# Shorter row rings, a second half tile of scores kept on chip, and turned rows written in place

**Profiler page.** One profiled execution on the slowest core, in us unless ns is written; L12 is line 12 of the kernel. 1 busy time (PEld: TensorE's weight loads), 2 busy tenths in 40 slices (PEclk: granted clock), 3 DMA queues, 4 the chain that ended last, 5 costly groups with the idle time before them and its releaser, 6 DMA issues.

```text
span 3545.2 us, 46072 instructions
## 1 busy us (share of the span) xinstructions
PE 3313.8 (93%) x13367; PEld 2185.9 (62%) x13367; DVE 2890.0 (82%) x6809; ACT 1527.0 (43%) x3467; POOL 2087.5 (59%) x1825
## 2 busy tenths in 40 slices
PE   9999899999999988999799999999979799999987
PEld 7887555544444445767688887888855365556622
DVE  6698764387987977898999899989988798997765
ACT  6335675122442222323455555555543344444432
POOL 6231234065665656676767666766666666666675
PEclk9999999999999999998899999999989999999999
DMA  6424665699999999999999999999999999999999
GB/s 221 133 65 136 143 180 184 222 369 319 380 347 381 349 369 380 383 404 384 404 397 404 395 387 397 406 396 394 388 381 412 392 408 410 402 392 410 376 409 372
DMA packets 437177, 1212.41 MB, mean 342 GB/s; under 512 B 65106, under 2 KB 148262, under 8 KB 436031
## 3 DMA queue, kind: packets, MB, share of 16 engines
q0 software_dynamic: 239616, 872.52, 63.2%
q1 hardware_dynamic: 171871, 304.15, 24.8%
q10 hardware_dynamic: 25440, 32.78, 2.7%
HBM read 1121.69 MB, written 87.60 MB: 341 GB/s over the span
## 4 chain that ended last, share of the span: by engine, by line
PE 54%; DMA 13%; DVE 6%; issue 4%; POOL 3%; ACT 2%; ACTq 0%; SPq 0%; DVEq 0%; POOLq 0%
PE open_q_and_scores_ps L2906 18%; PE open_sums_ps L2019 8%; PE open_h_T_ps L2033 4%; PE open_rows_ps L2990 3%; DMA late_v_rows<-in_peer_v,late_kept_idx 3%; PE open_h_T_ps L2884 3%; DMA late_u_rows<-in_peer_v,late_kept_idx 3%; PE open_q_and_scores_ps L2964 3%; PE open_q_and_scores_ps L2837 2%; PE open_sums_ps L2990 2%; PE open_h_T_ps L2814 2%; DMA late_v_rows<-in_peer_v,table_twin_idx 2%; DVE open_rows_ps L3406 2%; PE open_h_T_ps L2890 2%; PE open_sums_ps L2837 2%
## 5 line engine op out<-in xcount | busy, mean ns | idle before, releaser
L2765 POOL DMA_INDIRECT late_v_rows<-in_peer_v,late_kept_idx x573 | 548.4, 957 | 213.1 <-issue 134.1
L2752 POOL DMA_INDIRECT late_u_rows<-in_peer_u,late_kept_idx x320 | 485.3, 1517 | 256.1 <-DVE late_dots L3376 203.3
L3376 DVE CUSTOM_DVE_ANT_0 late_u_rows<-late_u_rows,open_rows_ps 128x1024 f32<-128x1024 f32 x432 | 521.4, 1208 | 10.1 <-DMA late_u_rows<-in_peer_u,late_expert_idx 9.7
L3412 DVE SCALAR_TENSOR_TENSOR late_x<-late_v_rows,late_weights,late_x 128x1024 f32<-128x1024 f32 x368 | 470.9, 1280 | 7.0 <-DMA late_v_rows<-in_peer_v,late_expert_idx 7.0
L2906 PE MATMUL open_q_and_scores_ps<-table_h_T_upper,table_u_T_upper 128*128 128x512 f32 x1024 | 423.5, 414 | 0.0
L2906 PE MATMUL open_q_and_scores_ps<-table_h_T_lower,table_u_T_upper 128*128 128x512 f32 x1024 | 402.0, 393 | 0.0
L2906 PE MATMUL open_q_and_scores_ps<-table_h_T_upper,table_u_T_lower 128*128 128x512 f32 x1024 | 401.1, 392 | 0.0
L1930 POOL DMA_INDIRECT open_u_rows<-in_peer_u,late_expert_idx x144 | 204.8, 1422 | 258.4 <-DVE late_dots L2362 136.0
L2765 POOL DMA_INDIRECT late_u_rows<-in_peer_v,late_kept_idx x259 | 243.8, 941 | 120.5 <-issue 36.5
L2990 PE MATMUL open_sums_ps<-late_v_rows,table_diag 128*128 128x512 f32 (+1 forms) x382 | 201.8, 643 | 61.9 <-DMA late_v_rows<-in_peer_v,table_twin_idx 33.9
L3119 ACT ACTIVATE table_u_T_upper<-open_h_T_ps 128x512 fp32r<-128x512 f32 x256 | 152.4, 595 | 206.6 <-PE open_h_T_ps L2884 206.6
(11 more groups left out here) (482 smaller groups left out, 7857.1 us busy)
## 6 DMA issues: line engine op xcount, KB each, us to landing
table_u_block<-in_peer_u SPq DMA_DIRECT2D x128, 512.0 KB, 7.4
scr_scores<-table_scores SPq DMA_DIRECT2D x32, 896.0 KB, 13.1
open_weight_columns<-in_w_in SPq DMA_DIRECT2D x64, 256.0 KB, 5.9
table_second_scores<-scr_scores SPq DMA_DIRECT2D x4, 4096.0 KB, 16.2
front_w_raw<-in_w_in SPq DMA_DIRECT2D x48, 256.0 KB, 5.3
table_first_scores<-scr_scores SPq DMA_DIRECT2D x3, 4096.0 KB, 17.2
scr_m<-open_gated SPq DMA_DIRECT2D x42, 256.0 KB, 6.2
late_v_rows<-in_peer_v,late_kept_idx POOLq DMA_INDIRECT x573, 9.4
```

The lines of the kernel that those rows point to most:

```text
L2752: pool.indirect_dma_start(u[k % U_RING][:], None, io["peer_u"][0], bass.IndirectOffsetOnAxis(ap=rows_of(n), axis=0)).then_inc(s_u[k % U_RI ...
L2765: pool.indirect_dma_start(slot[:], None, io["peer_v"][0], bass.IndirectOffsetOnAxis(ap=rows_of(m), axis=0)).then_inc(arrived, 16)
L3376: dve.tensor_tensor_reduce(u[k % U_RING][:], u[k % U_RING][:], h2_rows, 1.0, 0.0, ALU.mult, ALU.add, dots[:, n % COLS:n % COLS + 1]).then_ ...
L3412: dve.scalar_tensor_tensor(rows[:], slot[:], weight_of(m), rows[:], ALU.mult, ALU.add).then_inc(s_vsum, 1)
```

**Old kernel.**

| | before |
|---|---|
| time, median of 3 runs | 3558.8 us (3553.28 to 3561.22) |
| profiled execution, span | 3545.2 us |
| TensorE busy | 3313.8 us (93%) |
| VectorE busy | 2890.0 us (82%) |
| GpSimd busy | 2087.5 us (59%) |
| ScalarE busy | 1527.0 us (43%) |
| moved by DMA | 1212.41 MB, mean 342 GB/s |

**Reference program.**

```python
def peer(h, w_q, keys1, keys2, u, v):            # D_MODEL 1024, 8 heads, 128 x 128 experts, top 16
    ...
    def block(xb):                               # 128 tokens
        q = (xb @ w_q).reshape(B, PEER_HEADS, 2, PEER_DK // 2)
        s1 = jnp.einsum('bhd,hkd->bhk', q[:, :, 0], keys1)
        s2 = jnp.einsum('bhd,hkd->bhk', q[:, :, 1], keys2)
        v1, i1 = lax.top_k(s1, PEER_TOPK)
        v2, i2 = lax.top_k(s2, PEER_TOPK)
        ...
        top, pos = lax.top_k(cand, PEER_TOPK)
        idx = jnp.take_along_axis(cidx, pos, axis=-1)
        g = jax.nn.softmax(top, axis=-1)
        ue = u[idx]
        ve = v[idx]
        act = jax.nn.gelu(jnp.einsum('bd,bhkd->bhk', xb, ue), approximate=False)
        return jnp.einsum('bhk,bhkd->bd', g * act, ve)
```

**Modification.** Both rings have four slots, not seven. The freed space on chip holds the scores of a second half tile, in two pieces of 32 tokens, and a tile of its own for the turned rows of the tabled tiles, into which ScalarE writes them where the table and the queries read them; their way through HBM goes away. GpSimd runs its `v` gathers 11 steps behind those of `u`, not 12. Both halves of the first tabled tile are now picked from scores kept on chip; HBM takes six half tiles, not seven.

```diff
-U_RING, V_RING = 7, 7
-U_IN_MEMORY, ROW_SLOTS = 5, 8
+U_RING, V_RING = 4, 4
+EARLY_SLOTS = 3
...
-V_LAG, V_LAG_LAST = 12, 5
+V_LAG, V_LAG_LAST = 11, 5
...
-KEPT_TOKENS = (36, 28)
+KEPT_TOKENS = (36, 28, 32, 32)
+KEPT_AT = tuple(sum(KEPT_TOKENS[:k]) for k in range(len(KEPT_TOKENS)))
+KEPT_HALVES = sum(KEPT_TOKENS) // 64
...
-            self.stage = [one(f"scores{b}", [P, HALF_TILES - 1, STAGE_BLOCKS, P // 2]) for b in range(2)]
+            self.stage = [one(f"scores{b}", [P, HALF_TILES - KEPT_HALVES, STAGE_BLOCKS, P // 2]) for b in range(2)]
...
-        rows = [sb(f"u_rows{k}", [P, D]) for k in range(ROW_SLOTS)]
-        self.u, self.h2_next = rows[U_IN_MEMORY:] + rows[:U_IN_MEMORY - 1], rows[U_IN_MEMORY - 1]
+        self.hT = sb("table_h_T", [P, KC, TABLE_COLS])
+        self.h2_next = sb("h2_next", [P, D])
+        self.u = [sb(f"u_rows{k}", [P, D]) for k in range(U_RING)]
...
-        def store_hT(t):
-            sp.wait_ge(s_hT, t + 1)
-            if t in TABLED[:-1]:
-                sp.dma_start(scr["hT"][t - FIRST_TABLED], h2T[:]).then_inc(s_hTout.sem, 16)
...
-        def load_turned(ks):
-            for k in ks:
-                sp.wait_ge(s_hTout.sem, s_hTout.start + 16 * (k + 1))
-                sp.dma_start(B.h[:, :, k * P:(k + 1) * P], scr["hT"][k]).then_inc(s_hin.sem, 16)
...
-            for h in range(0 if k else 1, 2):
-                if k == 0:
+            for h in range(2):
+                if k == 1:
                     sp.wait_ge(s_block.sem, s_block.start + NK)
                     for b in range(2):
                         sp.wait_ge(s_sout[b].sem, s_sout[b].start + 16 * (NK // STAGE_BLOCKS // 2))
-                elif k > 1 or h:
+                else:
                     sp.wait_ge(s_pick.sem, s_pick.start + PICKS * (k - 1) + PICKS // 2 * (h + 1))
...
-            if NH * t:
+            if t in TABLED:
+                act.wait_ge(done.s_uprod, 2 * UNITS_OPEN)
+            elif t:
                 act.wait_ge(s_q, NH * t)
-            if t > FIRST_TABLED:
-                act.wait_ge(s_hTout.sem, s_hTout.start + 16 * (t - FIRST_TABLED))
-            if t == NE:
-                act.wait_ge(s_outp, NE + 1)
-                act.activation(B.h[:, :, (len(TABLED) - 1) * P:], chain_banks(t)[:].rearrange("p a (k t) -> p (a k) t", t=P), ACT.Copy)
-            act.activation(h2T[:], chain_banks(t)[:].rearrange("p a (k t) -> p (a k) t", t=P), ACT.Copy).then_inc(s_hT, 1)
+            turned = L.hT[:, :, columns_of(t)] if t in TABLED else h2T[:]
+            act.activation(turned, chain_banks(t)[:].rearrange("p a (k t) -> p (a k) t", t=P), ACT.Copy).then_inc(s_hT, 1)
...
-            act.wait_ge(s_hin.sem, s_hin.start + 16 * (len(TABLED) - 1))
+            act.wait_ge(s_outp, NE + 1)
             act.wait_ge(s_hT, NE + 1)
-            act.activation(B.hh[:], B.h[:], ACT.Copy).then_inc(s_hh.sem, 1)
+            act.activation(B.hh[:], L.hT[:], ACT.Copy).then_inc(s_hh.sem, 1)
...
-            act.activation(L.first_kept[:, b, :], pQS[:, b % 2, 0:KEPT_TOKENS[0]], ACT.Copy)
-            act.activation(B.kept[:, b, :], pQS[:, b % 2, KEPT_TOKENS[0]:SAM], ACT.Copy)
-            act.activation(B.stage[q % 2][:, :, b % STAGE_BLOCKS, :], pQS[:, b % 2, SAM:TABLE_COLS].rearrange("p (a t) -> p a t", t=SAM), ACT.Copy).then_inc(s_stage.sem, 1)
+            for at, buf in zip(KEPT_AT, L.kept):
+                act.activation(buf[:, b, :], pQS[:, b % 2, at:at + buf.shape[2]], ACT.Copy)
+            act.activation(B.stage[q % 2][:, :, b % STAGE_BLOCKS, :], pQS[:, b % 2, KEPT_HALVES * SAM:TABLE_COLS].rearrange("p (a t) -> p a t", t=SAM), ACT.Copy).then_inc(s_stage.sem, 1)
```

More of the change, by code:

```diff
@@ L1554, in __init__ @@
             first_scores = read.sb("table_first_scores", [P, NK, P // 2])
-        with Lent(nc, "right") as turned:
-            self.h = turned.sb("table_h_T", [P, KC, TABLE_COLS])
         self.uh, self.ul = ([sb(f"u_T_{n}{b}", [P, KC, P], F32R) for b in range(2)] for n in ("upper", "lower"))
         self.hh = sb("h_T_upper", [P, KC, TABLE_COLS], F32R)
-        self.kept = sb("second_scores_kept", [P, NK, KEPT_TOKENS[1]])
+        self.second_kept = sb("second_scores_kept", [P, NK, KEPT_TOKENS[1]])
         self.keys = sb("keys", [P, T, 2, P], BF16)
@@ L1630, in __init__ @@
             self.w_branch = {n: Weights(lent, f"w_{n}_o", io[f"w_{n}_o"][0]) for n in ("fox", "mem", "conv")}
-        rows = [sb(f"u_rows{k}", [P, D]) for k in range(ROW_SLOTS)]
-        self.u, self.h2_next = rows[U_IN_MEMORY:] + rows[:U_IN_MEMORY - 1], rows[U_IN_MEMORY - 1]
+        with Lent(nc, None) as scored:
+            third_kept = scored.sb("late_third_scores_kept", [P, NK, KEPT_TOKENS[2]])
+        self.hT = sb("table_h_T", [P, KC, TABLE_COLS])
+        self.h2_next = sb("h2_next", [P, D])
+        self.u = [sb(f"u_rows{k}", [P, D]) for k in range(U_RING)]
         self.v = [sb(f"v_rows{k}", [P, D]) for k in range(V_RING)]
@@ L1635, in __init__ @@
         self.idx_kept, self.g_kept = sb("kept_idx", [P, HEADS_KEPT, TOPK], U32), sb("kept_gate", [P, HEADS_KEPT, TOPK])
+        with Lent(nc, None) as scored:
+            fourth_kept = scored.sb("late_fourth_scores_kept", [P, NK, KEPT_TOKENS[3]])
+        sb("under_fourth_scores", [P, 2 * D])
+        self.mT, self.gain = sb("merged_T", [P, KC, P]), sb("norm2_gain", [P, D])
         self.x2.append(sb("x2_1", [P, D]))
-        self.mT, self.gain = sb("merged_T", [P, KC, P]), sb("norm2_gain", [P, D])
         self.side_stage = [sb(f"side_stage{b}", [P, 2, NK]) for b in range(2)]
@@ L1643, in __init__ @@
             self.table = TableBuffers(nc, lent)
+        self.kept = [self.first_kept, self.table.second_kept, third_kept, fourth_kept]
         half = NH // 2 * 2 * NK
@@ L2531, in experts @@
     after = lambda: Spent(*next(spent))
-    s_xnew, s_x2out, s_h2out, s_hTout, s_h2in, s_hin = (after() for _ in range(6))
+    s_xnew, s_x2out, s_h2out, s_h2in = (after() for _ in range(4))
     s_x2in, s_scout, s_side, s_sout, s_sin = ([after(), after()] for _ in range(5))
@@ L2544, in kept_scores, with columns_of @@
     def kept_scores(at):
-        return L.first_kept[:, :, at] if at < KEPT_TOKENS[0] else B.kept[:, :, at - KEPT_TOKENS[0]]
+        k = max(k for k in range(len(KEPT_AT)) if KEPT_AT[k] <= at)
+        return L.kept[k][:, :, at - KEPT_AT[k]]
+    def columns_of(t):
+        return slice((t - FIRST_TABLED) * P, (t - FIRST_TABLED + 1) * P)
     TURNS = 2
@@ L2680, in store_scores @@
             sp.wait_ge(s_stage.sem, s_stage.start + STAGE_BLOCKS * (q + 1))
-            sp.dma_start(scr["scores"].rearrange("a p n t -> p a (n t)")[:, 1:, q * STAGE_BLOCKS * SAM:(q + 1) * STAGE_BLOCKS * SAM],
+            sp.dma_start(scr["scores"].rearrange("a p n t -> p a (n t)")[:, KEPT_HALVES:, q * STAGE_BLOCKS * SAM:(q + 1) * STAGE_BLOCKS * SAM],
                          B.stage[q % 2][:].rearrange("p a n t -> p a (n t)")).then_inc(s_sout[q % 2].sem, 16)
@@ L2699, in sync @@
                 store_h2(t + 1)
-                store_hT(t + 1)
             if t + 2 <= NE:
@@ L2708, in sync @@
                 L.w_q[0].load(sp)
-            if t == NE - 2:
-                sp.wait_ge(s_outp, NE + 1)
-                load_turned(range(len(TABLED) - 1))
         sp.wait_ge(s_q, HEADS - NH // 2)
@@ L2722, in sync @@
         store_scores(NK // STAGE_BLOCKS - 1)
-        load_scores(FIRST_TABLED)
+        load_scores(FIRST_TABLED + 1)
         store_y(SHORT - 1)
@@ L2726, in sync @@
         for t in TABLED:
-            if t < NE:
+            if FIRST_TABLED < t < NE:
                 load_scores(t + 1)
@@ L2779, in gpsimd @@
                 pool.wait_ge(s_q, 4)
-            elif n == AHEAD_ROWS + ROW_SLOTS - U_IN_MEMORY:
+            elif n == AHEAD_ROWS + EARLY_SLOTS:
                 pool.wait_ge(done.s_uprod, 2 * UNITS_OPEN)
@@ L2835, in query @@
                 pe.wait_ge(s_qtk, two_back(R))
+            rows_T = L.hT[:, :, columns_of(R // NH)] if R // NH in TABLED else h2T[:]
             for k in range(KC):
-                ins = pe.matmul(query_bank(R)[:, 0:2 * NK], h2T[:, k, :], columns[:, k, :], start=(k == 0), stop=(k == KC - 1))
+                ins = pe.matmul(query_bank(R)[:, 0:2 * NK], rows_T[:, k, :], columns[:, k, :], start=(k == 0), stop=(k == KC - 1))
             ins.then_inc(s_q, 1)
@@ L2955, in pick_rows @@
                 pe.wait_ge(s_sck.sem, s_sck.start + HEADS - FIRST_KEPT)
-            if g % (PICKS // 2) == 0 and g + i:
-                pe.wait_ge(s_sin[h].sem, s_sin[h].start + 16 * (t - FIRST_TABLED + h))
+            if g % (PICKS // 2) == 0 and t > FIRST_TABLED:
+                pe.wait_ge(s_sin[h].sem, s_sin[h].start + 16 * (t - FIRST_TABLED))
             pe.wait_ge(s_hot.sem, s_hot.start + i + 1)
@@ L2961, in pick_rows @@
             for q in range(PICK):
-                at = (PICK * g + q) % SAM
-                read = B.scores[h][:, :, at] if t > FIRST_TABLED or h else kept_scores(at)
+                at = PICK * g + q
```

(15 more changed lines are left out.)

**Predicted.** Transfers were taken to bound the last 900 us, TensorE the table. Gains of 16 us less costs of 8 us (evictions 1, dotted steps 4, last stage 3) left 8 us net: 3551 us, range 3525 to 3583.

**After the run.** The kernel now needs 0.88% more time.

| | before | after |
|---|---|---|
| time, median | 3556.04 us (4 runs, 3552.87 to 3561.22) | 3585.9 us (4 runs, 3582.05 to 3586.91) |
| profiled execution, span | 3545.2 us | 3585.1 us |
| moved by DMA | 1212.41 MB | 1200.89 MB |

The kernel is slower: the ratio is 1.0088, 95% interval 1.0075 to 1.0101, or 30 us, although it moves 11.5 MB less.

A forecast was written before the change was run, and what follows sets the result against it.

The forecast's parts named there:

- one load of scores less: Last stage: seven loads of 4096 KB become six, on the path at 400 GB/s; gain 10.5 us.
- smaller stores: Table: 32 stores shrink from 896 to 768 KB, 10.5 us of transfers lying under TensorE; counted as 2 us gain.
- no way through memory for the turned rows: Before the table: three stores and three loads of 512 KB go, the loads where a gather is slow; gain 4 us.
- The two more ScalarE evictions per block: Table: about 0.2 us each, ScalarE busy 108 of 200 us, so next to nothing; counted as 1 us cost.
- the price of the rings: Fewer ring slots: cost of 4 us in the dotted steps and 3 us in the last stage.
- a cycle of 15.6 us for four slots: Dotted steps of 3.9 us: mostly fits landing 9.4, issue 1.5 and reading 1.2 us; cost 4 us.
- the transfers its limit: 2800 to 3000 us: DMA share 1.02 at 408 GB/s, while TensorE, VectorE and GpSimd have idle time.
- landings that get shorter: Last stage, eight slots: landings of 9.4 and 11.7 us should shorten with fewer rows queued; cost 3 us.
- My strongest way to the other side: Landings don't shorten, last stage loses 3% of 900 us, dotted steps 10 us: 3580 us; slower had chance 0.32.

**Why the prediction was wrong.**

I predicted 3551 us, 8 us under the 3558.8 us then known of the kernel before (5 us under its median of 3556.04 us), in a range that ended at 3583; the kernel took 3585.9 us. The main cause is that each ring, the tiles on chip that hold gathered rows, has four slots and not seven: with this alone, and none of the rest of the change, the kernel takes 3597.8 us, 44 us more than before. The saved traffic gives 14 us of that back, and 30 us remain (each kernel set against the kernel before of its own session).

The gain was sized nearly right. I counted 16 us for one load of scores less (10.5), smaller stores (2) and no way through memory for the turned rows (4; the three make 16.5). The whole change costs 14 us less than the short rings alone, and the stages put 13.7 us in the stretch after the table (the last steps with dot products), where it has one load of 4096 KB less. Leaving such a load out of the kernel before made that stretch 10.7 us shorter. The 4 us for the turned rows do not show: from the dot product of step 16 to that of step 150 both kernels take 471 to 472 us.

The two more ScalarE evictions per block cost nothing that can be seen, as I counted (1 us): the table takes 896 us before and 897 us after.

The step that failed is the price of the rings, 4 us for the steps with dot products and 3 us for the last stage, four tiles of tokens for which only rows of `v` come; measured, they are 19 and 27 us.

For the steps with dot products I took one pace, 3.9 us a step, and got a cycle of 15.6 us for four slots. That is about the pace beside the table (3.7 us a step), and there nothing was lost. But the steps after the table are faster, 3.1 us each from the first (2626.6 us) to the last (2797.6 us, 55 steps on), and 2.6 us from step 412 to step 440, where no load passes. Four slots then have 10.5 to 12.4 us for what my own numbers (1.5, 9.4 and 1.2 us for issue, landing and reading) put at 12.1 us, with no room for scatter. This stretch, with the late rows of its tile, takes 200.8 us with seven slots, 207.5 with five and 218.0 with four, other things equal, and 220.5 us when only the `v` ring has four. That the slots cost this is shown; by what cycle is only in part. Rows landed sooner with four slots (6.4 us after issue at the median, not 9 to 10), and of the 17 us only 4 lie in the undisturbed steps 412 to 440. Another 5 us are lost up to step 412, where two loads of scores pass, 1 us in the last steps, and 7 us behind the last dot product, where VectorE waits 12.4 us for the tile's last `v` rows and not 6.5. The saved load falls into the very stretch in which the short rings cost most, so that it took 207.0 us after the change.

For the last stage I called the transfers its limit, and counted on landings that get shorter, so that six slots fewer would cost almost nothing. The premise was read from a DMA share of 1.02 and 408 GB/s. A run shows that it does not hold there: four loads of 4096 KB left out of the four tiles made them 4.6 us shorter each, not the 10.5 us that 4.19 MB take at 400 GB/s (the load left out behind the table did give that, 10.7 us). VectorE is busy 176.5 of 191 us in the first of these tiles and TensorE 171 of 171 in the third; only in the last tile is no engine over 85% busy, and there eight slots cost just 2 us. Where two or three resources are each near full, a slot is, so I read it, also a reserve. With each gather's landing paired with its reading in the trace by the slot's semaphore, a row lay landed for 4.9 us on average before VectorE read it in the first tile of the kernel before, and for 2.3 us after. The argument that landings get shorter with fewer rows in flight was right (11.7 to 6.7 us for the rows in the `u` ring, 9.4 to 7.7 us for those in the `v` ring), and yet the tile takes 202.0 us and not 191.5.

Part of the reserve bridges the score loads. While one of 4096 KB passes, no row lands for 10 to 14 us with eight slots; VectorE then stands for up to 9.4 us, with fourteen for up to 4.6 us. With the loads cut into eight pieces spread over time, the eight-slot kernel took 3572.7 us, 11 us less of a loss, and its longest wait of VectorE for a row was 1.8 us; the fourteen-slot kernel gained nothing (3553.4 us). Some of the 11 us can be TensorE's clock, granted at 0.95 in the first two tiles with whole loads and at 1.00 with pieces; that was not separated. The loss of the four tiles was 27 us with the loads and 13 us with them left out of both kernels, so the loads make about half of it. Of the other 13 us, 8 lie in the third tile, in which TensorE is full and no load passes; it took 178.1 us with eight slots, 174.6 with twelve and 171.3 with fourteen. Whether they are too few landed rows to even out the steps of TensorE and VectorE, or too few rows in flight, stays open; no run separates the two. Over all four tiles twelve slots do as well as fourteen (718.8 and 718.4 us, 741.7 with eight).

My strongest way to the other side had the right place, a loss in the last stage and in the steps with dot products, and at 3580 us nearly the right size, but I took landings that do not shorten as its condition. They did shorten, and the loss came all the same, so that the size came near was in part luck.

**What to carry to other kernels.**

Size a ring for the fastest stretch that uses it, not for the usual one, and for the longest silence that it has to bridge: here four slots were free beside the table, at 3.7 us a step, and cost 19 us in the stretch behind it, at 3.1 us a step. A stage whose DMA share is 1 is not thereby bound by transfers; look whether an engine beside it is over 90% busy, as here, for then slots can be worth more than the queue's share says, and memory taken from them must be paid from what it buys. The direct way to find out is to leave some transfers out and see how much of their time comes back. Where memory is reused by stage, give tiles that have died to the ring: four more slots from a dead tile brought back 19 of 30 us.

**What the runs showed of the hardware.**

One large load shuts out nearly all gathers while it passes. Over 30 us around such a load (2895 to 2925 us of the kernel after) the queues show

```profile
q0 software_dynamic: 2041, 7.43, 64.9%
q1 hardware_dynamic: 144, 4.19, 32.8%
```

(packets, MB, share of the 16 engines' time): the load went in 128 packets of 32 KB, the gathers in packets of 4 KB, and no gather landed for 11.2 us, about the 10.5 us that 4.19 MB take at 400 GB/s. From 2912 to 2922 us the trace has 119 packets of the load and 127 of the gathers, nearly one for one, but 3.64 MB against 0.49 MB. Cut into pieces whose packets are 4 KB, the same bytes left no gap between landings over 3.5 us in the four tiles. The Trainium skill, "DMA: Bandwidth & Descriptors", section "Queues, rings and completion order", says that each DMA engine takes turns between queues packet by packet; the trace agrees with it, by these counts. The queue with packets eight times as large so took nearly all of the time for its length.

The DMA share stood at 0.98 at 373 GB/s and at 1.02 at 409 GB/s. It did not say how much more could be moved.

TensorE's granted clock fell behind long waits for rows: 0.72 from 2922 to 2930 us of the kernel after, behind a wait of 8.05 us, 0.95 over each of its first two tiles, and 1.00 in all four with the loads in pieces.
